# Gate and up units of a SwiGLU FFN: four token blocks of 264 in two interleaved pairs of seven block products, in place of one pair of 352 and a plain block

### What is the reference?

```python
h = _rmsnorm(x, P['norm_ffn_g'][layer]) * (1 + mod[:, 4]) + mod[:, 3]
gu = h @ P['ffn_w_gate_up'][layer]
x = x + mod[:, 5] * ((jax.nn.silu(gu[..., :FFN_HIDDEN]) * gu[..., FFN_HIDDEN:]) @ P['ffn_w_down'][layer])
```

### What was edited?

The 1056 tokens are cut into four blocks of 264 (QB), which make two pairs: pair 0 is blocks 0 and 1, pair 1 is blocks 2 and 3. Each pair goes through the seven block products, so a unit has 14 of them, in the order of `PRODUCT_STEPS` (number, pair), and no plain block. The token sums are made for both pairs, their buffers get other places in SBUF, and the scratch memory for DMA descriptors shrinks to 2048 bytes to make room. The second half of the hidden values of the plain group 0 leaves PSUM through a new item, `hidden_rest`, just ahead of the first gate unit's products. The diff, cut to its core:

```diff
-PRODUCTS = 9
+PRODUCT_STEPS = ((1, 1), (1, 0), (2, 1), (2, 0), (4, 1), (4, 0), (5, 1), (6, 1), (7, 1), (3, 1), (5, 0), (6, 0), (7, 0), (3, 0))
+PRODUCTS = len(PRODUCT_STEPS)
+STEP_OF = {key: i + 1 for i, key in enumerate(PRODUCT_STEPS)}
+PAIRS = (1, 0)
+HIDDEN = ((1, 1), (1, 0), (0, 1), (0, 0))
+COMBINED = 12
 U2_MADE, U3_MADE, U4_MADE, C21_MADE, C22_MADE, C12_MADE = range(1, 7)
-D_DONE, D_LAST, P1_DONE, P4_DONE, P2_DONE, P5_DONE, P6_DONE, P7_DONE, P3_DONE = range(1, 10)
+RAWS_MADE, T_MADE, T_HI_DONE = 4, 10, 6
+T3_LOW, T4_LOW = 7, 9
...
         dense("project", "ffn_w_gate_up", GROUPS, role="f_up", layer=layer, j=0)
+        first_up = items[-1]
         items.append(Item("t_rest", layer=layer))
         for g in range(1, GROUPS):
             down = Item("f_down", weights="ffn_w_down", col=g - 1, layer=layer, gate=5, j=g - 1, big=take("big", 8))
             up = seven("f_up", layer, g)
             sums_split(gate)
+            if g == 1:
+                items.append(Item("hidden_rest", of=first_up))
...
-                release(slot_of(gate.raw), product_done(gate, P2_DONE))
-                release(gate.hi[0], product_done(gate, P2_DONE))
+                release(slot_of(gate.raw), weights_used(gate))
+                release(gate.hi[0], weights_used(gate))
                 down.hi, up.raw = claim(), claim_raw()
-                release(gate.sums[0], product_done(gate, P3_DONE))
-                release(gate.sums_hi[0], product_done(gate, P3_DONE))
+                release(gate.sums[0], sums_used(gate))
+                release(gate.sums_hi[0], sums_used(gate))
...
-            return ps[:, (j + 3 * (f_downs[it.layer, 0].big % 2)) % 6, 0:BLK]
-
-        B0, B1, B2 = (slice(b * BLK, b * BLK + BLK) for b in range(3))
+            return ps[:, (j + 3 * (f_downs[it.layer, 0].big % 2)) % 6, 0:QB]
+
+        B0, B1 = [[slice((2 * r + h) * QB, (2 * r + h + 1) * QB) for r in range(2)] for h in range(2)]
+        PAIR = [slice(2 * r * QB, 2 * r * QB + 2 * QB) for r in range(2)]
...
-            def product(it, which):
-
-                act.wait_ge(*product_done(it, which))
+            def product(it, number, pair):
+
+                act.wait_ge(*product_done(it, number, pair))
 
             def gate_products(it, half):
 
                 if half == 0:
                     act.wait_ge(hid_lo, hidden_done(it, 0) - 1)
-                    for m in range(2):
-                        product(it, D_DONE + m)
-                        act.activation(tmp[:, m, B2], bank(it, m), ACT.Silu).then_inc(straight_left, 1)
-                    product(it, P1_DONE)
-                    act.activation(tmp[:, 0, B1], bank(it, 2), ACT.Copy).then_inc(p1_copied, 1)
-                    product(it, P2_DONE)
-                    act.activation(tmp[:, 0, B0], bank(it, 2), ACT.Silu).then_inc(straight_left, 1)
+                    for r in PAIRS:
+                        product(it, 1, r)
+                        act.activation(tmp[:, 0, B1[r]], bank(it, 0 if r else 2), ACT.Copy).then_inc(p1_copied, 1)
+                    for r in PAIRS:
+                        product(it, 2, r)
+                        act.activation(tmp[:, 0, B0[r]], bank(it, 0 if r else 2), ACT.Silu).then_inc(straight_left, 1)
                 else:
-                    act.wait_ge(combined_left, 6 * it.n + C22_MADE)
-                    act.activation(tmp[:, 1, 0:2 * BLK], tmp[:, 1, 0:2 * BLK], ACT.Silu)
-                    act.wait_ge(combined_left, 6 * it.n + C12_MADE)
-                    act.activation(tmp[:, 0, B1], tmp[:, 0, B1], ACT.Silu).then_inc(gate_made, 1)
+                    for r in PAIRS:
+                        act.wait_ge(*combined_at(it, r, C22_MADE))
+                        act.activation(tmp[:, 1, PAIR[r]], tmp[:, 1, PAIR[r]], ACT.Silu)
+                        act.wait_ge(*combined_at(it, r, C12_MADE))
+                        ins = act.activation(tmp[:, 0, B1[r]], tmp[:, 0, B1[r]], ACT.Silu)
+                    ins.then_inc(gate_made, 1)
 
             def up_products(it, half):
 
-                last = it.j == GROUPS - 1
                 if half == 0:
-                    if last:
-                        act.wait_ge(straight_left, 3 * it.n + 2)
-                        act.activation(f_hi[:, :, B2], tmp[:, 0:2, B2], ACT.Copy).then_inc(hid_hi, 1)
-                    product(it, P1_DONE)
-                    act.activation(f_sum[:, 0, B1], bank(it, 2), ACT.Copy).then_inc(p1_copied, 1)
+                    for r in PAIRS:
+                        product(it, 1, r)
+                        act.activation(f_sum[:, 0, B1[r]], bank(it, 0 if r else 2), ACT.Copy).then_inc(p1_copied, 1)
                 else:
-                    c = slice(0, 2 * BLK if last else TOK)
-                    for i, m in enumerate((1, 0)):
-                        act.wait_ge(hidden_made, it.n + i)
-                        act.activation(f_hi[:, m, c], tmp[:, m, c], ACT.Copy).then_inc(hid_hi, 1)
+                    for i, (r, m) in enumerate(HIDDEN):
+                        act.wait_ge(hidden_made, 4 * (it.n // 2) + i + 1)
+                        act.activation(f_hi[:, m, PAIR[r]], tmp[:, m, PAIR[r]], ACT.Copy).then_inc(hid_hi, 1)
 
...
                 elif it.kind == "t_rest":
                     act.wait_ge(*unit_end[ups[it.layer].unit])
-                    act.activation(h_hi[:, 0:4, B1], t3_raw, ACT.Copy).then_inc(t_hi_done, 1)
-                    act.wait_ge(t_made, 8 * it.layer + 7)
-                    for i, ks in ((2, slice(0, 2)), (3, slice(2, 3)), (4, slice(3, 4))):
-                        ins = act.activation(t_hi[:, ks, B2], t_raws[i], ACT.Copy)
-                    ins.then_inc(t_hi_done, 1)
+                    for r in PAIRS:
+                        act.activation(h_hi[:, 0:4, B1[r]], t3_raw[:, :, HALF[r]], ACT.Copy).then_inc(t_hi_done, 1)
+                    for i, r in enumerate(PAIRS):
+                        act.wait_ge(t_made, T_MADE * it.layer + T3_LOW + i)
+                        act.activation(t4_hi[:, :, HALF[r]], t4_raw[:, :, HALF[r]], ACT.Copy).then_inc(t_hi_done, 1)
+                elif it.kind == "hidden_rest":
+                    leave(it.of, 1)
...
             def up_straight(it):
 
                 dve.wait_ge(gate_made, it.n // 2 + 1)
-                for m in range(2):
-                    product(it, D_DONE + m)
-                    dve.tensor_tensor(tmp[:, m, B2], bank(it, m), tmp[:, m, B2], ALU.mult).then_inc(straight_left, 1)
-                if it.j == GROUPS - 1:
-                    dve.wait_ge(hid_hi, hidden_done(it, 0))
-                    low(f_lo[:, :, B2], f_hi[:, :, B2], tmp[:, 0:2, B2]).then_inc(hid_lo, 1)
-                product(it, P2_DONE)
-                dve.tensor_tensor(tmp[:, 0, B0], bank(it, 2), tmp[:, 0, B0], ALU.mult).then_inc(straight_left, 1)
+                for r in PAIRS:
+                    product(it, 2, r)
+                    dve.tensor_tensor(tmp[:, 0, B0[r]], bank(it, 0 if r else 2), tmp[:, 0, B0[r]], ALU.mult).then_inc(straight_left, 1)
+
+            def hidden_low(it, i):
+
+                r, m = HIDDEN[i]
+                dve.wait_ge(hid_hi, hidden_done(it, i))
+                low(f_lo[:, m, PAIR[r]], f_hi[:, m, PAIR[r]], tmp[:, m, PAIR[r]]).then_inc(hid_lo, 1)
 
             def combined(it, to):
 
-                u, w, v = to[:, 0, B1], to[:, 1, B1], to[:, 1, B0]
-                made = 6 * it.n
-                dve.wait_ge(p1_copied, it.n + 1)
-                product(it, P6_DONE)
-                dve.tensor_tensor(u, bank(it, 5), u, ALU.add).then_inc(combined_left, 1)
-                product(it, P7_DONE)
-                dve.wait_ge(combined_left, made + U2_MADE)
-                dve.tensor_tensor(w, bank(it, 0), u, ALU.add).then_inc(combined_left, 1)
-                dve.tensor_tensor(u, bank(it, 4), u, ALU.add).then_inc(combined_left, 1)
-                dve.wait_ge(combined_left, made + U3_MADE)
-                dve.tensor_tensor(v, bank(it, 3), w, ALU.add).then_inc(combined_left, 1)
-                dve.tensor_tensor(w, bank(it, 4), w, ALU.add).then_inc(combined_left, 1)
-                if it.role == "f_up":
-                    dve.wait_ge(combined_left, made + C22_MADE)
-                    dve.tensor_tensor(tmp[:, 1, 0:2 * BLK], to[:, 1, 0:2 * BLK], tmp[:, 1, 0:2 * BLK], ALU.mult).then_inc(hidden_made, 1)
-                product(it, P3_DONE)
-                dve.wait_ge(combined_left, made + U4_MADE)
-                dve.tensor_tensor(u, bank(it, 5), u, ALU.add).then_inc(combined_left, 1)
-                if it.role == "f_up":
-                    dve.wait_ge(combined_left, made + C12_MADE)
-                    dve.tensor_tensor(tmp[:, 0, B1], u, tmp[:, 0, B1], ALU.mult).then_inc(hidden_made, 1)
-                    last = it.j == GROUPS - 1
-                    c = slice(0, 2 * BLK if last else TOK)
-                    for i, m in enumerate((1, 0)):
-                        dve.wait_ge(hid_hi, hidden_done(it, i + last))
```

(238 more changed lines are left out.)

23 lines of the change are left out of this document (8 added, 15 removed).

### What did one profiled run look like?

How to read it: one execution, slowest core, us unless ns; L and a number is a source line. 1 busy time by engine, 2 the same in 40 slices (tenths; PEclk the granted TensorE clock), 3 DMA queues, 4 the chain that set the end, 5 groups by cost and what they waited for, 6 DMA issues and landing times.

```text
span 2437.2 us, 37047 instructions
## 1 busy us (share of the span) xinstructions
PE 2379.8 (98%) x15703; PEld 2268.7 (93%) x15703; DVE 1170.9 (48%) x2223; ACT 694.2 (28%) x1056; POOL 773.4 (32%) x652
## 2 busy tenths in 40 slices
PE   7999999999999999999999999999999999999998
PEld 5998878578999999999999999999999999999998
DVE  5277653557434444434446321546544444444445
ACT  5112324426222222212224211144421222122224
POOL 3231111113334433333333332133343343333431
PEclk9999999989999999999999999999999999999999
DMA  9424443960222222222222688311111111111111
GB/s 313 157 68 145 126 132 103 312 210 23 70 87 87 68 72 70 87 70 87 87 70 70 216 283 302 104 37 35 35 53 52 36 52 52 37 51 52 53 53 72
DMA packets 163970, 249.12 MB, mean 102 GB/s; under 512 B 6165, under 2 KB 150826, under 8 KB 162527
## 3 DMA queue, kind: packets, MB, share of 16 engines
q1 hardware_dynamic: 150762, 179.29, 22.4%
q0 software_dynamic: 4784, 63.31, 7.5%
q10 hardware_dynamic: 8260, 4.15, 0.6%
HBM read 228.04 MB, written 62.54 MB: 119 GB/s over the span
## 4 chain that ended last, share of the span: by engine, by line
PE 78%; DVE 1%; ACT 1%; issue 0%; ACTq 0%; DVEq 0%
PE ps L2844 32%; PE ps L2884 12%; PE ps L2882 12%; PE ps L2883 11%; PE ps L3034 4%; PE ps L2988 3%; PE ps L3169 1%; PE ps L3057 1%; PE ps L3361 0%; PE ps L3204 0%; DVE x L1875 0%; PE ps L3378 0%; PE ps L3078 0%; PE ps L3071 0%; DVE tmp L2435 0%
## 5 line engine op out<-in xcount | busy, mean ns | idle before, releaser
L2844 PE MATMUL ps<-h_hi,w_slot 128*128 128x352 f32 x2112 | 537.6, 328 | 3.0 <-DVE acc_s L1966 1.4
L2635 POOL TENSOR_TENSOR w_slot<-w_raw,w_slot 128x512 fp32r<-128x512 f32 x240 | 304.1, 1300 | 679.5 <-DVE w_sum L2028 552.5
L2844 PE MATMUL ps<-f_hi,w_slot 128*128 128x352 f32 x1920 | 467.7, 323 | 0.0
L2884 PE MATMUL ps<-h_hi,w_slot 128*128 128x352 f32 x1280 | 413.0, 323 | 0.0
L2882 PE MATMUL ps<-h_hi,w_slot 128*128 128x352 f32 x1280 | 412.8, 323 | 0.0
L2883 PE MATMUL ps<-h_lo,w_slot 128*128 128x352 f32 x1280 | 411.2, 321 | 0.0
L1965 DVE SCALAR_TENSOR_TENSOR x<-ps,mod,x 128x704 f32<-128x704 f32 (+1 forms) x384 | 270.6, 747 | 288.0 <-PE ps L2844 287.6
L2844 PEld LDWEIGHTS ps<-h_hi,w_slot 128*128 128x128 f32 x2112 | 370.2, 188 | 22.0 <-issue 18.8
L2844 PE MATMUL ps<-h_lo,w_slot 128*128 128x352 f32 x1056 | 339.2, 321 | 0.0
L2844 PEld LDWEIGHTS ps<-f_hi,w_slot 128*128 128x128 f32 x1920 | 333.8, 188 | 4.9 <-issue 4.1
L2621 POOL TENSOR_TENSOR w_slot<-w_raw,w_slot 128x512 fp32r<-128x512 f32 x132 | 178.4, 1377 | 490.1 <-ACT w_slot L1389 481.7
(11 more groups left out here) (399 smaller groups left out, 3209.3 us busy)
## 6 DMA issues: line engine op xcount, KB each, us to landing
w_raw<-in_ada_w SPq DMA_DIRECT2D x48, 1024.0 KB, 5.6
w_raw<-in_ffn_w_gate_up SPq DMA_DIRECT2D x44, 1024.0 KB, 5.1
out_kv_sample<-in_cache_b_kv POOLq DMA_DIRECT2D x8, 4088.0 KB, 21.5
w_raw<-in_ffn_w_down SPq DMA_DIRECT2D x22, 1024.0 KB, 4.9
w_raw<-in_e_w_in SPq DMA_DIRECT2D x11, 1024.0 KB, 5.6
w_raw<-in_o_w_in SPq DMA_DIRECT2D x10, 1024.0 KB, 17.5
cache<-in_cache_b_kv SPq DMA_DIRECT2D x16, 512.0 KB, 6.4
out_kv_sample<-in_cache_b_kv POOLq DMA_DIRECT2D x8, 1016.0 KB, 9.9
```

The lines of the kernel that those rows point to most:

```text
L2635: pool.tensor_tensor(w_slot[slot_of(it.raw)][:, c], w_raw[it.raw.slot][:, c], w_slot[it.hi[0]].bitcast(F32)[:, c], ALU.subtract).then_inc( ...
L2844: mm = pe.matmul(big(t)[:, b, 0:BLK], wt, xt[:, k, b * BLK:b * BLK + BLK], start=(k == 0 and n == 0), stop=(k == K - 1 and n == 2))
L2884: return pe.matmul(bank(it, j), w_low, x_high, start=False, stop=last, skip_group_check=True)
```

### What were the times without the change?

| | before |
|---|---|
| time, median of 3 runs | 2440.2 us (2438.15 to 2442.3) |
| span of the profiled execution | 2437.2 us |
| TensorE matmuls (PE) busy | 2379.8 us, 98%, 15703 instructions |
| weight loads of TensorE (PEld) busy | 2268.7 us, 93% |
| VectorE (DVE) busy | 1170.9 us, 48% |
| ScalarE (ACT) busy | 694.2 us, 28% |
| GpSimd (POOL) busy | 773.4 us, 32% |

### What happened to the run time?

The edit cost 0.86% of the run time.

The kernel after took 2462.45 us (median of 4 runs, 2461.38 to 2463.9), the kernel before, beside it, 2441.25 us (4 runs). The ratio is 1.0086 with a 95% interval of 1.0071 to 1.0100: some 21 us slower. The span of the profiled execution grew from 2437.2 to 2461.4 us.

A forecast was written before the change was run, and what follows sets the result against it. TensorE, never resting, was taken as the bound: 2440.2 us, minus 17 for cheaper units, plus 33 for 18 waits and 12 for the first gate units, gives 2468, shaded to 2464 us; range 2422 to 2485 us.

The forecast's parts named there:

- The place and the cause of the wait: At each gate unit TensorE waits for ScalarE's late copy of product 1, needed 2.94 us after the unit begins.
- The 18 waits: Gate units right after an up unit: TensorE waits 1.85 us at each of 18, 33 us.
- The two first gate units: First gate unit of each layer: token-sum copies and half the plain hidden unit also stand ahead, some 6 us each, 12 us.
- The cheaper unit: Each of 40 units on TensorE goes from 21.0 to 20.6 us, 0.43 us less, 17 us in all.
- pace of 0.159 us: TensorE before the change: one matmul of 352 columns starts every 0.159 us, from 314 matmuls in 50 us.
- what a matmul costs beyond its columns at 2.4 GHz: TensorE: some 0.012 us for each instruction, the same with 352 and 264 columns, so 0.122 us for 264.
- The weight load: TensorE: 0.122 us per matmul stays above the 0.116 us pace that weight loads must set.
- shaded down by 4 us: Sum of 2468 us lowered to 2464 us, as VectorE's chain may be shorter than scaled.
- on the other side: ScalarE comes in time, no wait appears and only the columns count: 2423 us; chance of faster 0.3.

### Why was the prediction right in its cause, and where its terms were off?

The main cause: the change removed the plain block that had stood at the head of each unit, and put the next use of product 1's PSUM bank 2.9 us behind the start of a unit, where it had been 11.5 us. In the 20 gate units, which follow an up unit at once, ScalarE's copy of product 1 out of PSUM came too late for that, and TensorE waited 39.9 us where it had not waited before. With ScalarE's order changed so that this copy goes first, and waits only for the values that it overwrites, and all else as in the changed kernel, the time was 2413.4 us: 49.1 us less than the changed kernel's 2462.45 and 28.5 us less than the 2441.8 us of the kernel before beside it. The start times of the matmuls in the profiles say the same: the 40 gate and up units together took 845.6 us before, 867.0 us after the change, and 817.6 us with the waits taken away. The change saved 28.0 us in the units and lost 49.5 us to the waits.

- The place and the cause of the wait: right. The forecast named ScalarE's copy of product 1, behind the copies to f_hi and the weight sums, in the 18 gate units that follow an up unit, and behind the token sums and half of the plain hidden unit in the two first ones. The trace showed 20 waits on exactly that copy. Putting the weight sums behind it took away 16.6 us; letting the first copy wait only for the two low parts that it overwrites, a further 16.2 us. The forecast had the copy done 4.8 us after the unit before ended; TensorE went on 4.5 to 4.8 us after.
- The 18 waits, forecast as 1.85 us each, 33 us: right in size. The profile has about 1.5 us of idle each, and removing them made the 18 units 31.3 us shorter by the profiles, 1.74 us each, and the kernel 32.8 us faster. The view counts idle from the modelled end of a matmul, so from start to start more is lost. In the gate unit that begins at 2088.32 it is 2.02 us between two matmuls (2091.11 to 2093.13) that stand 0.12 us apart otherwise, so 1.90 us, where the view says 1.74; and the next matmul starts 0.23 us later (2093.36), another 0.11 us lost.
- The two first gate units, forecast as 6 us each, 12 us: the idle was 6.6 us each, but the two units took 18.1 us longer in the changed kernel than with the waits taken away. This term was too small by 6 us, of which some 5 us are a lower granted clock behind the wait, which the forecast did not reckon with. (Taking these two waits away alone, with the other 18 already gone, made the kernel 16.3 us faster.)
- The cheaper unit, forecast as 0.43 us less in each of 40, 17 us: this term was mis-sized most. It was 0.70 us a unit, from 21.14 to 20.44 us, 28.0 us in all, and the time with the waits gone says 28.5. The forecast's pace of 0.159 us came from 314 matmuls in 50 us. The windows view counts those that reach over an edge of the stretch too; 312 start in it, a pace of 0.160 us, and it holds 13.5 us of down tiles, which run at 0.159. A unit of 132 matmuls (the plain block's, which stand under the same lines L2882 to L2884, among them) ran at 21.14 / 132 = 0.1601 us for 352 columns, and an up unit of the changed kernel, from 2067.91 to 2088.32, at 20.41 / 168 = 0.1215 us for 264. So what a matmul costs beyond its columns at 2.4 GHz was 0.0135 us before and 0.0115 us after, not 0.012 both times. Why it is smaller with 264 columns is not known.
- The weight load, which was held to stay hidden because loads alone keep a pace of 0.116 us or less: nothing speaks against it, since at 0.1215 us what comes on top of the columns is no more than with 352. The margin is small.

The saving came out 11 us larger than forecast and the waits 4 to 5 us larger, and the forecast had been shaded down by 4 us, for a shorter chain on VectorE that no row showed. Forecast 2464 us, measured 2462.45: the closeness of the total owes something to luck, as these errors cancel. That the time could end on the other side, at 2423 us if ScalarE came in time, was a fair statement of what was at stake: with ScalarE in time it was 2413 us.

### What carries over to other kernels?

When a stretch of work is cut out of a saturated engine's stream, ask what it had been hiding: list each hand-over behind it, and work out anew how long the other engine has until its result is needed. Here a copy of 0.4 us had been needed 11.5 us into a gate unit, 7.7 us of which were the plain block; afterwards it was needed at 2.9 us, and 1.9 us of work that was not urgent stood ahead of it in the same queue. Where an engine works through its instructions in the order of the program, as ScalarE does here, put the short operation that the bound engine waits for ahead of the long one that it needs later, and let it wait only for what it really overwrites: that was worth 49 us here, more than the 28 us that the cheaper units save.

### What did the runs show of the hardware?

The granted clock of TensorE fell after the two long waits. Windows view, layer 0 of the changed kernel: PE busy, PEld, DVE, ACT, POOL busy, clock, DMA.

```profile
624.00:629.00 5.00, 5.00 (x37) 5.00 (x36) 1.93 (x2) 1.93 (x2) 1.73 (x2) 1.00 0.19 27
629.00:636.50 7.50, 0.93 (x8) 0.72 (x6) 5.52 (x5) 5.50 (x7) 2.85 (x2) 0.71 0.30 124
636.50:640.00 3.50, 3.49 (x16) 3.49 (x17) 0.00 (x0) 0.63 (x2) 3.14 (x3) 0.50 0.00 0
640.00:644.00 4.00, 4.00 (x25) 4.00 (x25) 0.00 (x0) 0.39 (x1) 0.00 (x0) 0.69 0.00 0
644.00:650.00 6.00, 6.00 (x52) 6.00 (x51) 0.75 (x2) 1.92 (x1) 2.63 (x3) 1.00 0.51 175
```

TensorE had been busy without a break at clock 1.00 and then stood still for 6.6 us; when it went on it had 0.50, the lower of its two levels, 1.2 GHz, and matmuls of 264 columns started 0.22 us apart and not 0.12 (timeline, TensorE):

```profile
636.51 0.59 PE L2923 MATMUL ps<-h_hi,w_slot 128*128 128x264 f32 x1 [6.58 <-ACT tmp L1612]
636.90 0.42 PE L2924 MATMUL ps<-h_lo,w_slot 128*128 128x264 f32 x1
637.12 0.42 PE L2925 MATMUL ps<-h_hi,w_slot 128*128 128x264 f32 x1
```

From 636.90 to 642.40 us there are 25 such steps, 5.5 us, which at 0.1215 us take 3.0 us: the lower clock cost 2.5 us beyond the wait itself, and as much in layer 1. The same wait of 6.6 us does not always cost the same: with the 18 short waits taken away and the two long ones left, only 12 steps of 0.22 us followed it in layer 0, from 635.00 to 637.64 us, 1.2 us more than at the full clock. The waits of 1.5 us show no such fall: the stretch 2050 to 2100 us, with one of them in it, has a mean of 1.00.

The fall fits what the Trainium skill says on the page "TensorE: Matmul & The Clock Gate", in the section "What's actually happening": the array's clock is by default throttled to 1.2 GHz, and activity releases it to 2.4 GHz. This trace agrees, with 0.50 after the long wait and 1.00 before it.

Weight loads of 128 by 128 in fp32r ran beside matmuls of 264 columns at a pace of 0.1215 us, with one load for each matmul and TensorE busy 50 us of 50. In the kernel before, with 128 columns to stream, such loads (of float32) and their matmuls ran at some 0.11 us each (the 16 loads took 1.86 us); so by this estimate blocks much narrower than 264 columns should not get proportionally cheaper. No run here tried them.
